# Residual sums of a Strassen-style MLP: eight VectorE operations in place of twelve on GpSimd

**Profile.** One profiled execution on the slowest core, in us unless ns is written; L12 is line 12 of the kernel. 1 busy time (PEld: TensorE's weight loads), 2 busy tenths in 40 slices (PEclk: granted clock), 3 DMA queues, 4 the chain that ended last, 5 costly groups with the idle time before them and its releaser, 6 DMA issues.

```text
span 1478.3 us, 25442 instructions
## 1 busy us (share of the span) xinstructions
PE 1429.5 (97%) x10435; PEld 1359.6 (92%) x10435; DVE 940.4 (64%) x1501; ACT 590.6 (40%) x1043; POOL 447.3 (30%) x412
## 2 busy tenths in 40 slices
PE   7999999999999999999989998999989999999998
PEld 7999888888899988878889998999989999999998
DVE  5544777476665533443289879787896869878223
ACT  7422333233412222332135653457335563357222
POOL 1200011244465100035453125341353225430153
PEclk9999999999999999999999999999999999999999
DMA  7663111112321301074647464474535645352203
GB/s 226 212 196 106 30 32 41 44 47 87 125 81 44 100 29 29 16 255 153 208 122 103 91 92 73 89 93 89 84 79 88 99 85 74 79 72 52 58 28 118
DMA packets 198831, 137.89 MB, mean 93 GB/s; under 512 B 15920, under 2 KB 188144, under 8 KB 198448
## 3 DMA queue, kind: packets, MB, share of 16 engines
q0 software_dynamic: 67680, 60.34, 22.4%
q1 hardware_dynamic: 128848, 71.77, 16.7%
q10 hardware_dynamic: 2192, 4.20, 0.8%
HBM read 123.15 MB, written 14.16 MB: 93 GB/s over the span
## 4 chain that ended last, share of the span: by engine, by line
PE 83%; DVE 9%; issue 4%; ACT 2%; POOL 1%; DMA 1%; POOLq 0%; SPq 0%; ACTq 0%; DVEq 0%
PE ps L373 13%; PE ps L375 12%; PE ps L374 12%; PE ps L2075 11%; PE ps L2077 11%; PE ps L2076 11%; PE ps L1489 4%; PE ps L1878 2%; PE ps L1896 2%; DVE tops L2643 1%; PE ps L1579 1%; PE ps L1605 1%; DVE wlo L2675 1%; DVE wlo L358 1%; DVE ch L2669 1%
## 5 line engine op out<-in xcount | busy, mean ns | idle before, releaser
L2075 PE MATMUL ps<-tops,whi 128*128 128x264 f32 x1568 | 449.9, 287 | 18.6 <-issue 17.7
L2077 PE MATMUL ps<-tops,wlo 128*128 128x264 f32 x1568 | 447.4, 285 | 0.0
L2076 PE MATMUL ps<-tops,whi 128*128 128x264 f32 x1568 | 446.7, 285 | 0.0
L2075 PEld LDWEIGHTS ps<-tops,whi 128*128 128x128 f32 x1568 | 297.1, 189 | 21.2 <-issue 19.9
L2076 PEld LDWEIGHTS ps<-tops,whi 128*128 128x128 f32 x1568 | 297.4, 190 | 0.1
L2077 PEld LDWEIGHTS ps<-tops,wlo 128*128 128x128 f32 x1568 | 297.3, 190 | 0.0
L373 PE MATMUL ps<-xhi,whi 128*128 128x352 f32 x816 | 270.5, 331 | 10.5 <-DVE xlo L2190 3.5
L375 PE MATMUL ps<-xhi,wlo 128*128 128x352 f32 x816 | 262.7, 322 | 0.0
L374 PE MATMUL ps<-xlo,whi 128*128 128x352 f32 x624 | 200.8, 322 | 0.0
L985 ACT ACTIVATE whi<-wraw 128x512 fp32r<-128x512 f32 x196 | 122.3, 626 | 195.0 <-PE ps L2077 187.5
L373 PEld LDWEIGHTS ps<-xhi,whi 128*128 128x128 f32 x816 | 154.0, 189 | 20.1 <-issue 7.5
(11 more groups left out here) (309 smaller groups left out, 2338.2 us busy)
## 6 DMA issues: line engine op xcount, KB each, us to landing
wraw<-in_w_up POOLq DMA_DIRECT2D x64, 256.0 KB, 4.7
wraw<-in_w_up SPq DMA_DIRECT2D x48, 256.0 KB, 2.8
wraw<-in_w_down POOLq DMA_DIRECT2D x48, 256.0 KB, 4.6
wraw<-in_w_down SPq DMA_DIRECT2D x36, 256.0 KB, 2.9
raw<-in_w_xo SPq DMA_DIRECT2D x16, 512.0 KB
kx<-in_cache_mem_k POOLq DMA_DIRECT2D x16, 512.0 KB, 6.1
raw<-in_w_in SPq DMA_DIRECT2D x14, 512.0 KB
spill<-hT POOLq DMA_DIRECT2D x8, 528.0 KB, 6.9
```

The lines of the kernel that those rows point to most:

```text
L2075: pe.matmul(out, w_split(whi, j)[:, k, :], x1, start=k == 0 and i != 1, stop=False, skip_group_check=True)
L2076: pe.matmul(out, w_split(whi, j)[:, k, :], x2, start=False, stop=False, skip_group_check=True)
L2077: mm = pe.matmul(out, w_split(wlo, j)[:, k, :], x1, start=False, stop=k == KH - 1, skip_group_check=True)
```

**Timings so far.**

| | before |
|---|---|
| time, median of three runs | 1482.38 us (1481.9 to 1485.06) |
| profiled execution: its own time | 1480.08 us |
| span of the profiled execution | 1478.3 us |
| TensorE busy | 1429.5 us (97%) |
| VectorE busy | 940.4 us (64%) |
| ScalarE busy | 590.6 us (40%) |
| GpSimd busy | 447.3 us (30%) |
| mean granted TensorE clock | 0.991 |
| chain that ended last | TensorE 83%, VectorE 9%, issue 4% |

**Reference program.**

```python
def sqrelu_mlp(xn, w_up, w_down):
    return jnp.square(jax.nn.relu(xn @ w_up)) @ w_down
...
        hp = hp + sqrelu_mlp(rms_norm(hp, g_mlp[l]), w_up[l], w_down[l])
...
        hs = hs + sqrelu_mlp(rms_norm(hs, g_mlp[l]), w_up[l], w_down[l])
```

**Change tried.** The twelve GpSimd additions of a down half-stage go: four of V into the lower-left quarter of `hT`, four of V into the lower-right one, four subtractions of U from the upper-right one. VectorE makes the two V sums of a block as one operation of 1056 columns, with V read twice through a broadcast, ahead of its evacuation of product 4, and the U subtraction ahead of that of product 6. The wait of VectorE at the start of the next up half-stage goes, and so does one of its waits for a sum at product 5.

```diff
@@ GpSimd, in the loop over the jobs of all half-stages
-                    if ph % 2 and 14 <= r < 18:
-                        p = r - 14
-                        pool.wait_ge(s_jev, evacuated(ph, 3, p))
-                        pool.tensor_tensor(hT[:, KH + p, 0:HT], hT[:, KH + p, 0:HT], vsum[p][:], ALU.add).then_inc(s_hadd, 1)
-                    if ph % 2 and 18 <= r < 22:
-                        p = r - 18
-                        pool.tensor_tensor(hT[:, KH + p, HT:T], hT[:, KH + p, HT:T], vsum[p][:], ALU.add).then_inc(s_hadd, 1)
-                    if ph % 2 and 22 <= r < 26:
-                        p = r - 22
-                        pool.wait_ge(s_jev, evacuated(ph, 5, p))
-                        pool.tensor_tensor(hT[:, p, HT:T], hT[:, p, HT:T], usum[:, p, :], ALU.subtract).then_inc(s_hadd, 1)
@@ VectorE, x_sum
-                    if up and ph:
-                        dve.wait_ge(s_hadd, HADD_FROM + 12 * (ph // 2))
@@ VectorE, job_evacuate
-                adds = HADD_FROM + 12 * (ph // 2)
+                adds = HADD_FROM + 2 * KH * (ph // 2)
...
                 if i == 4:
+                    both = two(hT[:, KH + p, :])
+                    dve.tensor_tensor(both, both, vsum[p][:].unsqueeze(1).broadcast_to([P, 2, HT]), ALU.add).then_inc(s_hadd, 1)
                     dve.wait_ge(s_hadd, adds + p + 1)
                     into(h21, h21, out, ALU.subtract)
                 if i == 5:
                     into(u, out, u, ALU.add)
-                    dve.wait_ge(s_hadd, adds + KH + p + 1)
                     into(h22, out, h22, ALU.add)
                 if i == 6:
-                    dve.wait_ge(s_hadd, adds + 2 * KH + p + 1)
+                    dve.tensor_tensor(h12, h12, u, ALU.subtract).then_inc(s_hadd, 1)
+                    dve.wait_ge(s_hadd, adds + KH + p + 1)
                     into(h12, out, h12, ALU.add)
```

**Outcome.** New time over old: 0.9834, so faster.

The changed kernel took 1458.49 us (median of four runs, 1457.27 to 1459.49). The kernel before took 1482.67 us beside it. The ratio is 0.9834, with a 95% interval of 0.9817 to 0.9851; by it 24.6 us are gone, 8.2 us per down half-stage (24.2 us by the two medians). The forecast was 1458 us.

A forecast was written before the change was run, and what follows sets the result against it. TensorE was taken to bound the half-stages as long as VectorE keeps up with its jobs. Three down half-stages were to give back nearly 3 x 8.5 = 25.5 us, for 1458 us, between 1453 and 1468.

The forecast's parts named there:

- VectorE is slow because GpSimd adds beside it: Second half of a down half-stage: GpSimd's additions lengthen VectorE operations, 1.25 to 2.98 us and 0.68 to 6.95 us.
- 8.5 us lost per down half-stage, from the count of matmuls: Second half of a down half-stage: 412 matmuls take 58 us, against 49.5 us at the first half's rate.
- VectorE has room for 7.8 us more: Down half-stage: VectorE takes eight new operations, about 7.8 us, yet gains 5 to 6 us and stays nearly full.
- a microsecond lost per half-stage: Densest VectorE steps (product 4), about 3.6 us against 2.9 us for a job: a microsecond lost at most.
- Which additions cost: VectorE time per down half-stage: 11.4 us from four long operations, about 2 us from those beside the U subtractions.
- the lead of one to three jobs: Down half-stage: VectorE's work runs one to three jobs ahead of TensorE, so its densest steps cost little.
- The way to the other side: Long VectorE operations have another cause; VectorE takes 7.8 us more in three half-stages, about 1505 us; chance of slower 0.03.

**Why the prediction was right.**

The main cause: GpSimd's additions held VectorE, VectorE's late work stopped TensorE once in each down half-stage, and without the additions these stops are gone. What TensorE waited for at the matmuls of the half-stages fell from 17.1 us (three stops of some 5.5 us and little else) to 1.5 us. With the sums left out on both engines and twelve additions of other data into scratch put on GpSimd, which nobody waits for, the kernel took 1482.53 us (ratio to the kernel before 1.0001); without those additions 1457.21 us. The changed kernel took 1458.49 us, where 1458 was forecast. The mechanism and the size were right; that the number came within 0.5 us is luck, since the runs of the changed kernel alone spread over 2.2 us.

1. **VectorE is slow because GpSimd adds beside it: right, shown.** In the kernel before an operation on 1056 columns took 2.98 us instead of 1.25, and a weight split 6.95 us instead of 0.68, in each case until 0.6 to 1.1 us after the end of GpSimd's addition, or of the last in a row. In the changed kernel they take 1.25 and 0.69 us. Scratch additions brought 2.99 and 6.96 us back; memsets at the same places, which kept GpSimd at least as busy (26.6 us of 45, against 23.5) but have no input, left 1.25 and 0.68 us, and the kernel took 1458.78 us.
2. **8.5 us lost per down half-stage, from the count of matmuls: right to 0.3 us.** The forecast divided matmuls by the rate of the undisturbed stretch (233 in 28 us). After the change 58 us of the second down half-stage hold 481 matmuls instead of 412, which is 8.3 us; the first and the third gained 8.6 and 7.9 us by the same count, and the ratio of the times gives 24.6 / 3 = 8.2 us. Taking one half-stage for all three was not argued, but held. The count had the lower clock in it too: before, TensorE stood still for 5.5 us and then ran for some 5 us at half its clock.
3. **VectorE has room for 7.8 us more: right.** The new operations took 1.25 us (1056 columns) and 0.71 us (528), 4 x 1.25 + 4 x 0.71 = 7.8 us. VectorE is busy for 16.3 us less in the whole run, 5.4 us per down half-stage, where 5 to 6 were forecast. It is busy for 53.8 us of 58 in the second half of a down half-stage and for 24.9 of 25 in its densest stretch, where one step takes 3.7 us (from 904.99 to 908.68) against 2.9 for a job, and still TensorE makes 375 matmuls in 45 us there; with the eight operations left out it makes 376. The forecast allowed for a microsecond lost per half-stage; without any sums the kernel took 1457.21 us, 1.3 us less in all, which the noise doesn't tell from nothing.
4. **Which additions cost: said only loosely.** The forecast put 11.4 us of holding to the V additions and 2 us to the U subtractions. Moving the U subtractions alone gained nothing (1482.71 us). Of the V additions, moving either four gave about 15.5 of the 24.6 us: 1466.52 us with the four into the lower-right quarter moved, which run in a row, 1467.57 us with the four into the lower-left quarter moved, which run one at a time. A later theory, that single additions are absorbed and only the row of four costs, was wrong. VectorE works ahead of TensorE: some 3.5 to 6 us of holding per half-stage never reached TensorE, which stood still for 5.5 us of the 11.4 held in the kernel before, 1.6 of 6.5 with the row moved, and 2.0 of 5.5 with the single ones moved. That fits the lead of one to three jobs (2.9 us each) that the forecast gave VectorE. Why the last two kernels lose the same is not shown.
5. **The way to the other side**, that the long operations had another cause and VectorE would only get more to do, for 1505 us, is ruled out by the 1458.49 us measured and by the scratch additions, which brought the long operations back.

**What to carry to other kernels.**

An engine that looks idle isn't free help: before work goes to GpSimd, look in the timeline for VectorE operations that are several times their usual length, and at whether they end with a GpSimd operation. Twelve GpSimd additions cost 8.2 us per half-stage here, while the eight VectorE operations in their place cost nothing measurable, since VectorE, although over 90% busy in that stretch, still worked ahead of TensorE. The price of a stall is best read from how many matmuls a stretch holds against an undisturbed one, because that counts the lower clock after the stop as well as the stop.

**What the runs showed of the hardware that was not expected.**

- GpSimd additions in a row let no VectorE operation with two SBUF operands in between them: beside five (908.74 to 915.57) one of 0.68 us took 6.95 us, and beside four (5.69 us, with the lower-left V additions moved to VectorE) one of 1.25 us took 6.78 us.
- GpSimd is held too. With the lower-right V additions moved to VectorE, each of the four U subtractions of the first down half-stage began 0.2 us after a VectorE operation on SBUF operands. Beside one of 1.25 us it took 2.27 us, beside one of 0.68 us 1.71 us, so each ended 1.2 us after the VectorE operation did. This is read from the timeline alone:

```profile
920.92 1.25 DVE L2640 TENSOR_TENSOR tops<-ch,tops 128x1056 fp32r<-128x1056 f32 x1
921.09 2.27 POOL L975 TENSOR_TENSOR hT<-hT,tt 128x528 f32<-128x528 f32 x1 [8.60 <-DVE hT L2675]
...
928.90 0.68 DVE L2672 TENSOR_TENSOR wlo<-wraw,whi 128x512 fp32r<-128x512 f32 x1
929.06 1.71 POOL L975 TENSOR_TENSOR hT<-hT,tt 128x528 f32<-128x528 f32 x1 [1.39 <-DVE hT L2675]
```

- A VectorE operation with one operand in PSUM wasn't lengthened: beside the last of these (929.06 to 930.77) an evacuation that began at 929.50 took 0.70 us, and the next operation, with both operands in SBUF, 1.22 us instead of 0.69.
- In the run with memsets in place of additions, those of 1056 columns (1.34 us) went on beside VectorE operations of 1.25 us with no effect on these.
